# Rotating the rotary keys of a hybrid attention layer on VectorE instead of GpSimd

### What is the reference?

```python
h = rms_norm(x, g_in)
proj = h @ w_in                      # 1024 -> c_q 256, c_kv 128, k_pe 64, z_a 512, cb, cc, cx, z_c 512 each
kv = (rms_norm(c_kv, g_ckv) @ w_ukv).reshape(B, S, 4, 256)
k_nope, v = kv[..., :128], kv[..., 128:]
k = concat([k_nope, broadcast(k_pe)], -1)          # 192 wide, k_pe the same for the 4 heads
k = rms_norm(k, g_k);  q = rms_norm(q, g_q)        # over 192
k = concat([k[..., :128], apply_rope(k[..., 128:], cos, sin)], -1)
# apply_rope(t): t1, t2 = halves of 32;  [t1*cos - t2*sin, t2*cos + t1*sin]
o = causal_attention(q, k, v)                      # SEQ 8192, 4 heads
y_attn = rms_norm(o * silu(z_a), g_oa)
y_conv = rms_norm(cb * conv3(cc * cx) * silu(z_c), g_oc)
x = x + concat([y_attn, y_conv], -1) @ w_o
return x + sigmoid(rms_norm(x, g_pl) @ w_plg) * (p @ w_pl)
```

### What was edited?

The seven instructions of a group's rotation (the gain, the root, two products, a difference, a sum, a copy) go from GpSimd's program to VectorE's, with the same operands and the same waits. The first of them stands in step 5 of `kv`, right behind the sum of `ssx`; the others keep their places as steps 0 to 4 of `kr`. The planning model has new costs for them and new pace and priority values, so the order of the list changes on every engine.

```diff
-PACE = {PE: 0.94454, ACT: 0.89977, DVE: 0.94892, POOL: 1.12}
+PACE = {PE: 0.94454, ACT: 0.90119, DVE: 0.93445, POOL: 1.1188}
...
-               0.65, POOL: 0.72}, {ACT: 0.18, DVE: 1.35}, ...
+               0.95}, {ACT: 0.18, DVE: 1.35}, ...
...
-        "kr": [{POOL: 0.85}, {POOL: 0.75}, {POOL: 0.75}, {POOL: 0.95}, {POOL: 0.35}, {PE: 0.25}, {DVE: 0.42}],
+        "kr": [{DVE: 0.3}, {DVE: 0.3}, {DVE: 0.3}, {DVE: 0.35}, {DVE: 0.2}, {PE: 0.25}, {DVE: 0.42}],
...
-REST = {"xs": 0.21996, "uk": 1, "trq": 0, "kvw": 1, "cn": 1, "cv": 0, "q": -0.41758, "za": 0, "xkl": 14,
-        "kvs": 10, "trk": 1, "kv": 0.14323, "kr": 0, "end": 0, "s": 0.24522, "e": 0, "k": 0.57727, "v": 0,
-        "epw": 1, "wc": 0.78616, "out": 0}
-LIVE = {"cv": (13, 4), "q": (2, 4), "za": (1, 0), "kv": (8, 0), "wc": (8, 3), "out": (5, 4)}
+REST = {"xs": 0.21996, "uk": 0.91605, "trq": 0, "kvw": 0.3, "cn": 1, "cv": 0, "q": -0.41758, "za": 0, "xkl": 0,
+        "kvs": 9.94, "trk": 1, "kv": 0.14323, "kr": 0, "end": 0, "s": 0.24522, "e": 0.026503, "k": -0.43776,
+        "v": 0.097879, "epw": -0.22035, "wc": 0.78016, "out": 0}
+LIVE = {"cv": (12, 4), "q": (2, 4), "za": (1, 0), "kv": (8, 0), "wc": (8, 3), "out": (5, 4)}
...
                     dve.tensor_reduce(out=ssx[gp][:], in_=gtmp[:], axis=AX.X, op=ALU.add).then_inc(*sig("ssx", a))
+                    dve.wait_ge(*on("cst", a, 1))
+                    if a == 0:
+                        dve.wait_ge(*on("gkr"))
+                    else:
+                        dve.wait_ge(*on("krb", a - 1))
+                    tt(krg[:], cst[gp][:, :, 128:192], bc(g_kr_b[:], 1, 4), ALU.mult).then_inc(*sig("krg", a))
...
+            elif kind == "kr" and st < 5:
...
+                if st == 0:
+                    dve.wait_ge(*on("rsx", a))
+                    dve.wait_ge(*on("krg", a))
+                    tt(krg[:], krg[:], bc(rsx[a % 2][:], 2, 64), ALU.mult).then_inc(*sig("krx", a))
+                elif st == 1:
...
+                    tt(halves(ra), halves(krg), bc(cK, 2, 2), ALU.mult)
+                elif st == 2:
+                    tt(halves(rb), halves(krg), bc(sK, 2, 2), ALU.mult).then_inc(*sig("krb", a))
+                elif st == 3:
+                    dve.wait_ge(*on("krb", a))
+                    if a:
+                        dve.wait_ge(*on("trk", a - 1))
+                    tt(krd[:, :, 0:32], ra[:, :, 0:32], rb[:, :, 32:64], ALU.subtract)
+                    tt(krd[:, :, 32:64], ra[:, :, 32:64], rb[:, :, 0:32], ALU.add).then_inc(*sig("krh", a))
+                elif st == 4:
+                    dve.wait_ge(*on("krh", a))
+                    dve.tensor_copy(out=krd[:, :, 64:128], in_=krd[:, :, 0:64]).then_inc(*sig("krd", a))
```

More of the change, by code:

```diff
@@ L32 @@
           "epi_gate_a": ("eg1", "eg2", "eg"),
-          "rope_p": ("krg", "krx", "krb", "krh", "krd"),
+          "rope_v": ("krg", "krx", "krb", "krh", "krd"),
           "on_v": ("oa_r", "oa_n", "ob_r", "ob_n", "OTb", "yo"),
@@ L147 @@
         "kv": [{PE: 1.15}, {PE: 1.15}, {PE: 1.15, ACT: 0.44}, {PE: 1.15}, {ACT: 0.44, DVE: 0.69}, {ACT: 0.8, DVE:
-               0.65, POOL: 0.72}, {ACT: 0.18, DVE: 1.35}, {ACT: 0.36}, {ACT: 0.18}, {DVE: 1.1}, {PE: 0.25, DVE: 0.5},
+               0.95}, {ACT: 0.18, DVE: 1.35}, {ACT: 0.36}, {ACT: 0.18}, {DVE: 1.1}, {PE: 0.25, DVE: 0.5},
                {ACT: 0.5}, {PE: 0.43}, {ACT: 1}, {PE: 0.43}, {PE: 0.35, ACT: 1}, {PE: 0.35}, {DVE: 0.3}, {ACT: 0.18},
                {ACT: 0.18}],
-        "kr": [{POOL: 0.85}, {POOL: 0.75}, {POOL: 0.75}, {POOL: 0.95}, {POOL: 0.35}, {PE: 0.25}, {DVE: 0.42}],
+        "kr": [{DVE: 0.3}, {DVE: 0.3}, {DVE: 0.3}, {DVE: 0.35}, {DVE: 0.2}, {PE: 0.25}, {DVE: 0.42}],
         "trk": [{DVE: 0.7}, {DVE: 0.4}, {DVE: 0.4}] + [{DVE: 1}] * 5 + [{}, {}],
@@ L1407, in gated, with halves @@
             return dve.scalar_tensor_tensor(out=out_, in0=in_, scalar=gain, in1=other, op0=ALU.mult, op1=ALU.mult)
+        def halves(t):
+            return t[:].rearrange("p s (a b) -> p s a b", a=2)
         def fold(step, q, u, n):
@@ L1638, in vector_program @@
                        bc(sscp[a % 4][:, 1, :], 2, 4), ALU.add).then_inc(*sig("ssk2", a, 0))
+            elif kind == "kr" and st < 5:
+                cK = turns_of(a // 4)[:, 0, 4 * (a % 4):4 * (a % 4) + 4, :]
+                sK = turns_of(a // 4)[:, 1, 4 * (a % 4):4 * (a % 4) + 4, :]
+                if st == 0:
[3 more added lines that the diff above has]
+                elif st == 1:
+                    dve.wait_ge(*on("krx", a))
+                    if a:
+                        dve.wait_ge(*on("krh", a - 1))
+                    if a in (0, 4, 8):
+                        dve.wait_ge(*on("trs", (0, 1, 3)[a // 4]))
+                    tt(halves(ra), halves(krg), bc(cK, 2, 2), ALU.mult)
[3 more added lines that the diff above has]
+                    dve.wait_ge(*on("krb", a))
+                    if a:
+                        dve.wait_ge(*on("trk", a - 1))
[4 more added lines that the diff above has]
+                    dve.tensor_copy(out=krd[:, :, 64:128], in_=krd[:, :, 0:64]).then_inc(*sig("krd", a))
             elif kind == "kr" and st == 6:
@@ L1717, in tt @@
             return pool.tensor_tensor(out=out_, in0=a, in1=b, op=op)
-        def halves(t):
-            return t[:].rearrange("p s (a b) -> p s a b", a=2)
         def load_xk(G):
@@ L1744, in gpsimd_program @@
                 load_xk(2)
-            elif kind == "kvs":
-                pool.wait_ge(*on("gkr"))
             elif kind == "kv":
@@ L1751, in gpsimd_program @@
                     load_xk(a + NXK)
[L1752 to L1781, removed]
             elif kind == "k":
```

### What did one profiled run look like?

How to read it: one execution, slowest core, us unless ns; L and a number is a source line. 1 busy time by engine, 2 the same in 40 slices (tenths; PEclk the granted TensorE clock), 3 DMA queues, 4 the chain that set the end, 5 groups by cost and what they waited for, 6 DMA issues and landing times.

```text
span 912.9 us, 22081 instructions; the slowest of 8 cores (905.0 to 912.9 us)
## 1 busy us (share of the span) xinstructions
PE 839.0 (92%) x6796; PEld 517.5 (57%) x6796; DVE 422.5 (46%) x740; ACT 704.3 (77%) x1332; POOL 182.7 (20%) x284
## 2 busy tenths in 40 slices
PE   3696999999988889999999999999999999999987
PEld 0362455545766777676565666655455555566633
DVE  2569687777688874634112100024424414401066
ACT  3575768866567878888999999968877877899835
POOL 3000000000066775544330221020010001010200
PEclk9898999999998999999999999999999999999988
DMA  7994011008085554410582000000230232210002
GB/s 147 228 173 134 2 55 41 1 6 134 1 139 95 94 94 84 76 31 2 81 141 94 2 2 2 1 1 2 79 119 1 81 117 94 82 25 2 2 1 92
DMA packets 14366, 58.37 MB, mean 64 GB/s; under 512 B 2224, under 2 KB 2352, under 8 KB 10672
## 3 DMA queue, kind: packets, MB, share of 16 engines
q0 software_dynamic: 5616, 31.26, 19.9%
q1 hardware_dynamic: 8640, 25.70, 8.1%
HBM read 77.70 MB, written 8.39 MB: 94 GB/s over the span
## 4 chain that ended last, share of the span: by engine, by line
PE 77%; DMA 6%; issue 5%; ACT 5%; DVE 4%; POOL 1%; SPq 0%; DVEq 0%; ACTq 0%; POOLq 0%
PE bk L1090 13%; PE bk L1106 13%; PE bk L1092 12%; PE bk L941 7%; PE bk L1168 6%; PE bk L1141 5%; PE bk L1048 5%; PE bk L952 4%; DMA wo_zc<-w_zc 3%; PE bk L1049 3%; DMA turns_i<-pos_own 2%; ACT pt L1366 2%; PE bk L1179 1%; PE bk L1062 1%; DMA xo<-x_ownT 1%
## 5 line engine op out<-in xcount | busy, mean ns | idle before, releaser
L1366 ACT ACTIVATE pt<-bk,rstdk 128x512 bf16<-128x512 f32 (+3 forms) x640 | 369.2, 627 | 45.5 <-PE bk L1106 23.1
L1106 PEld LDWEIGHTS bk<-Vp,pt 128*128 128x128 bf16 x2176 | 172.1, 98 | 124.5 <-issue 16.0
L1106 PE MATMUL bk<-Vp,pt 128*128 128x129 bf16 x2176 | 235.2, 220 | 4.8 <-POOL pt L1717 3.4
L1090 PE MATMUL bk<-QpT,KcT 128*128 128x512 bf16 (+3 forms) x640 | 221.0, 346 | 7.4 <-ACT pt L1366 4.2
L1092 PE MATMUL bk<-QrT,KrT 128*128 128x512 bf16 (+3 forms) x640 | 221.2, 347 | 0.0
L1717 POOL TENSOR_TENSOR pt<-pt,maskb 128x256 bf16<-128x256 bf16 x128 | 86.8, 684 | 264.9 <-ACT pt L1366 262.3
L1653 DVE RECIPROCAL rsum<-bk 128x2 f32<-128x2 f32 x32 | 5.4, 169 | 198.9 <-PE bk L1106 198.8
L1090 PEld LDWEIGHTS bk<-QpT,KcT 128*128 128x128 bf16 x640 | 61.8, 97 | 35.1 <-issue 26.1
L1048 PE MATMUL bk<-w_kv,xk 128*128 128x192 bf16 x512 | 79.0, 250 | 2.8 <-ACT cst L1308 1.5
L1049 PE MATMUL bk<-xk 128*128 128x128 bf16 x512 | 77.5, 222 | 0.0
L1168 PE MATMUL bk<-x1b,s_w_plg 128*128 128x512 bf16 x256 | 65.9, 391 | 0.0
(11 more groups left out here) (183 smaller groups left out, 1324.8 us busy)
## 6 DMA issues: line engine op xcount, KB each, us to landing
xk<-x_kvT POOLq DMA_DIRECT2D x16, 1024.0 KB, 9.3
outT<-outst SPq DMA_DIRECT2D x32, 256.0 KB, 2.0
x<-x_resT SPq DMA_DIRECT2D x3, 2048.0 KB, 9.6
xo<-x_ownT SPq DMA_DIRECT2D x4, 1040.0 KB, 5.8
xo<-x_ownT SPq DMA_DIRECT2D x8, 260.0 KB, 7.6
xo<-x_ownT POOLq DMA_DIRECT2D x2, 1040.0 KB, 25.6
s_w_o<-w_o POOLq DMA_DIRECT2D x1, 2048.0 KB, 17.5
s_w_plg<-w_plg POOLq DMA_DIRECT2D x1, 2048.0 KB, 29.6
```

What stands on the lines that cost most here:

```text
L1090: pe.matmul(ps[:, c0:512], lhsT=KcT[:, kb * 128:(kb + 1) * 128], rhs=QpT[a][:, h, c0:512], start=True, stop=False)
L1106: ins = pe.matmul(bank(use, a, h)[:, 256 * (q % 2):256 * (q % 2) + 129], lhsT=pt[:, b % NPT, 128 * q:128 * q + 128], rhs=Vp[:, kb, 0:129], ...
L1366: act.activation(out=pt[:, b % NPT, c0:512], in_=bank("S", a, b)[:, c0:512], func=AF.Exp, scale=rstdk[:, kb, h:h + 1], bias=0.0).then_inc( ...
```

### What were the times without the change?

| | |
|---|---|
| time, median of 3 runs | 918.44 us (917.11 to 944.51) |
| the profiled execution | 914.51 us, span of its slowest core 912.9 us |
| spans of the 8 cores | 905.0 to 912.9 us |
| PE busy | 839.0 us (92%) |
| ACT busy | 704.3 us (77%) |
| DVE busy | 422.5 us (46%) |
| POOL busy | 182.7 us (20%) |
| chain that ended last | PE 77%, DMA 6%, issue 5%, ACT 5%, DVE 4%, POOL 1% |

### Did it help?

New time over old: 0.9878, so faster.

The kernel after takes 906.55 us (median of 10 runs, 904.62 to 909.19) where the kernel before, measured with it, takes 918.25 us; the ratio is 0.9878, with a 95% interval of 0.9863 to 0.9893, so it is faster by some 11 us. On this program the cores of a die are at times held at a lower clock, so beside the times I use the median span of those cores whose granted clock stayed at 0.97 or more: 910.0 us before (909.8 to 910.5 in the three sets of runs made for the experiments), 901.9 us after, 8 us less.

A forecast was written before the change was run, and what follows sets the result against it. TensorE was taken to set the pace while the keys are made. About 5 us less waiting and perhaps 3 from a steadier stretch, against some 4 of slip, gave 918.4 - 4, about 915 us, range 906 to 926.

The forecast's parts named there:

- At most 18 us of idle time, where the keys are made: While keys are made, 250 to 460 us: TensorE sets the pace but isn't full, so at most 18 us can be regained.
- Some 5 us less waiting for rotated keys and masks: Among the keys: TensorE waits about 5 us less for rotated keys and for masks queued behind a rotation on GpSimd.
- 3 from a steadier stretch: Where the keys are made: perhaps 3 us gained because the stretch runs more steadily.
- 4 of slip: Among the keys: some 4 us lost as the fuller VectorE delays its other steps, which feed TensorE.
- 2.1 us a group on VectorE, 33 in all: Rotation's cost on VectorE: 0.35 to 0.41 us per large instruction, half that for the three others; 33 us in all.
- Unless its instructions shrink while GpSimd is quiet: VectorE, 250 to 340 us: seven groups add 15 us and fill it, unless work moves out or its instructions shrink.
- the strongest way to the other side: VectorE becomes the limit from 250 to 340 us, its 15 us land on the path, nothing is regained: 930 us.

### Why was the prediction right in direction and range, and wrong about the cause?

**The outcome.** Predicted were 915 us and a range of 906 to 926; measured were 906.55 us, at the very edge of the range, and a gain of 11 us (ratio 0.9878, 0.9863 to 0.9893) where 3 or 4 had been forecast. That the time fell inside the range was luck: it got there by a cause that the prediction didn't have.

**The main cause** is one number of the plan, not the move. The new priority `v`, 0.097879 for 0, lets the scores of attention run 5.6 tiles ahead of their products with the values in the list behind the last key, where they ran 4.2 ahead. The kernel before with nothing but this changed, and only behind the last key, took 907.95 us beside 915.5 (ratio 0.9919, 0.9896 to 0.9943), and its span (the median of its cores with a granted clock of 0.97 or more) was that of the kernel after, 901.9 us, where the kernel before has 910.0. The kernel after with only this taken back took 916.08 us (ratio 1.0009 to before, 0.9998 to 1.0020). Whatever the engine of the rotation, attention, the stretch behind the last key, lost 28.4 us or more with the short lead and 23.9 or less with the deep one ("lost" is the length of the stretch less the time that TensorE's columns take at 2400 a microsecond). In the kernel before with the deeper lead, attention lost 5.6 us less and the tail 0.9; the other 1.6 us of the 8.1 aren't placed. ScalarE, which makes the exponentials between the two products, is busy 142.6 of 150 us from 450 to 600 us in the kernel before, so it has little room to catch up; that this is why a short lead turns its delays into gaps of TensorE was argued from the waits (22.9 us of idle time ahead of the weight loads of one core, 12.9 with the deeper lead) and not tried by itself.

**"At most 18 us of idle time, where the keys are made."** The bound was well read, but it bounded the wrong stretch: the prediction took the change to act only from 250 to 460 us, while the order of the steps is new on every engine to the end. TensorE's idle time in those stretches went from 18.5 to 20.1 us, and the gain came behind them. This is the step that failed. The diff showed the new `v`, `k` and `e`, which name steps of attention, and the prediction didn't follow them.

**"Some 5 us less waiting for rotated keys and masks, 3 from a steadier stretch, against 4 of slip."** The first term held: the wait for rotated keys fell from 2.7 to 0.7 us and the waits for masks from 4.6 to 1.9, 4.7 us in all. The slip was of the size forecast too: the waits for VectorE's copy of the transposed keys rose from 0.7 to 4.4 us. The steadier stretch didn't show: TensorE's idle time rose, and from 270 to 340 us the granted clock was 0.95 on the slowest core of both kernels. The waits named here add up to 1.0 us less, but the keys lost 39.9 us, 3.9 more than before: the forecast of a gain there has the wrong sign, and what made up the other 5 us isn't placed. With the rotation on VectorE in exactly the old order, the span was 917.5 us, 7.5 more than before; with VectorE planned for and the old priorities it was 912.0, 2 more. With the new order it was 901.9 on VectorE and 905.4 on GpSimd. So the move pays, by 3.5 us, only in a list made for it, and that list gives nothing over the old one with the deeper lead: from the kernel with the deeper lead alone (span 901.9 us) to the whole change (901.9 us) nothing is left for the move. By the ratios the rest of the change may be worth 0.4% (0.9919 and 0.9878, with intervals that just miss each other), but the two come from different sets of runs, in which the kernel before itself took 915.5 and 918.25 us, so that much isn't shown.

**"2.1 us a group on VectorE, 33 in all."** It was 2.6 a group and 41.1 in all: the large instructions took 420 to 449 ns where 350 to 410 had been taken, the small ones 282 and 317 where half of that had been. The size was off by a quarter.

**"Unless its instructions shrink while GpSimd is quiet."** They did: VectorE's busy time grew by 18 us and not 41. With GpSimd kept busy beside the kernel after, by seven like instructions a group that nobody reads, the time was 917.67 us (ratio 1.0027 to before), all of the loss among the keys (50.5 us for 39.9), part of it by masks that came later. So the quiet GpSimd kept the kernel from a loss that would have used up the whole gain. That run didn't reach the 930 us of the strongest way to the other side, but it has the gain of the deeper lead, 8 us, in it: without that gain and with a busy GpSimd the kernel would be near 926 us, an estimate from the two runs' numbers that no run tried.

**Still open.** With `v` put back to 0 in the whole plan of the kernel after, attention lost 35.5 us, and with `v` put back only behind the last key 32.5 us, where the kernel before loses 28.9 at the same mean lead. So the mean is not all that counts: at the short lead the rest of the new order costs attention 3.6 us or more, at the deep one it gains 1.1 (22.2 us beside 23.3 in the old order). Why wasn't tried.

### What carries over to other kernels?

A change that comes with a new schedule is two changes: take the old code in the new order and the new code in the old order before crediting either. Count what each stretch loses against its work, and do it to the end of the kernel, not only where the diff's code acts. Where one engine feeds another that is nearly full and is fed by it in turn, the distance between the two in the list may be worth more than the engine on which a side task runs.

### What did the hardware show that was not expected?

A VectorE product of 4 elements a partition took 565 ns on average while GpSimd rotated keys and 155 ns when it didn't. For core 7 of the kernel before the median is 612 and the longest 1444 ns, as long as the slowest instructions of GpSimd's rotation there (1172 to 1438 ns). The first of the 16 (in the second view: start, length) ends within 0.02 us of the GpSimd instruction that began before it:

```profile
L1404 DVE TENSOR_TENSOR sscp<-rsx x16: 153/612/1444, 254.8 to 425.7; 128x4 f32<-128x4 f32 x16
```

```profile
254.54 0.94 POOL L1717 TENSOR_TENSOR ra<-krg,trig 128x256 f32<-128x256 f32 x1 [0.20 <-POOL krg L1717]
254.82 0.68 DVE L1404 TENSOR_TENSOR sscp<-rsx 128x4 f32<-128x4 f32 x1
```

The product that reads PSUM (`gtmp`, 687 and 689 ns) and the sums with one input (`ssx`, 677 and 680 ns) didn't change, and products with two inputs in SBUF did (`Vp`, 842 to 752 ns; `rb`, 420 ns alone and 719 beside GpSimd's repeated work). The Trainium skill, "SBUF — State Buffer", section "SBUF: two separate sides", says that a VectorE instruction in a mode that uses two ports, or with two SBUF inputs beside a GpSimd instruction that reads SBUF, and the GpSimd instruction hold one pair of ports in turn, for the whole instruction. The rows of the two-input products agree, in which forms grew and in how long the longest waited. A form with one input grew as well, the `TENSOR_SCALAR` of 128x512 f32 on the tables of angles (679 ns before, 428 after); no row shows its mode.
